# The last block's 24 input-projection blocks as three products of rounded parts and remainders

## What was changed

The 24 blocks become three products each. ScalarE rounds each block's weights two blocks ahead of TensorE, GpSimd makes the remainders, and the entry writes the normed operand as a rounded part, a remainder, and a plain copy for the gates' product. The rounded weights have homes in memory that is free at the time: from block 10 on there are two of them, so that block i + 2 can be rounded only after TensorE has used block i. The gates' product moves behind the first block; the decay, the gates' turning and the LRU steps are shifted a little against the blocks.

```diff
+        sides = lambda name, address: halves(at(f"block_high_{name}", KT, address))
+        self.block_high = {"conv": sides("conv", conv_at + 8 * tile), "branch": sides("branch", branch_at), "o": sides("o", proj_at + 8 * tile),
+                           "xl": sides("xl", proj_at + 16 * tile),
+                           "apart": [nc.alloc_sbuf_tensor_at(f"block_high_apart{q}", [P, KT, P], F32R, offset=address)[:, :, :]
+                                     for q, address in enumerate((silu_at, level_at))]}
+        self.plain = self.conv[:, 0:8, :]
...
+    elif stage == ("ffn2", 1):
+        scalar_block_round(X, m, S, i - len(FFN_ORDER))
...
+BLOCKS, VECTOR_ROUNDED = 24, ()
+def block_home(i):
+    return "conv" if i == 0 else ("o", "branch", "apart")[i % 3] if i < 10 else ("xl", "apart")[i % 2]
+def block_before(i):
+    return next((j for j in range(i - 1, -1, -1) if block_home(j) == block_home(i)), -1)
+def scalar_block_round(X, m, S, i):
+    b, before = RING.first["xl", 2] + i, block_before(i)
+    X.act.wait_ge(*S.loaded[b % SLOTS].at(b))
+    if i >= 2:
+        X.act.wait_ge(*S.used.at(RING.first["xl", 2] + before))
+    if i == 10:
+        X.act.wait_ge(*S.tap.at("lru", 3, KT - 1))
+    for q in range(2):
+        S.high.by(X.scalar.copy(m.block_high[block_home(i)][q], halves(m.raw[b % SLOTS])[q]), b, q)
...
+def pool_block_rest(X, m, S, i):
+    b = RING.first["xl", 2] + i
+    for q in range(2):
+        X.pool.wait_ge(*(S.high_dve if i in VECTOR_ROUNDED else S.high).at(b, q))
+        S.rest.by(X.gpsimd.tensor_tensor(halves(m.low[b % SLOTS])[q], halves(m.raw[b % SLOTS])[q],
+                                         m.block_high[block_home(i)][q].bitcast(F32), ALU.subtract), b, q)
...
-    x = m.operand
-    tensor_mlstm_gates(X, m, S)
-    finish(tensor_blocks(X, m, S, ("xl", 2), 4, x, S.out_act, plain_at(S, "norm1")))
-    tensor_gates_by_token(X, m, S)
     side = tensor_lru(X, m, S)
-    for name, n in (("lru_gate", 4), ("xm", 8), ("merge", 8)):
-        for _ in tensor_blocks(X, m, S, (name, 2), n, x, S.out_act):
+    for i in range(BLOCKS):
+        b, high = RING.first["xl", 2] + i, m.block_high[block_home(i)]
+        if i == 0:
+            tensor_entry_block(X, m, S, b, high, S.rest, "norm1")
+            tensor_mlstm_gates(X, m, S)
+        else:
+            tensor_split_block(X, m, S, b, high, S.rest, m.split_x)
+        X.free[b % BANKS] = [S.out_act.at(b)]
+        if i > 3:
             next(side, None)
+        if i == GATES_TURNED:
+            tensor_gates_by_token(X, m, S)
...
-    scalar_mlstm_gates(X, m, S)
-    finish(scalar_blocks(X, m, S, ("xl", 2), 4, m.XL))
-    scalar_gates_by_token(X, m, S)
     scalar_lru_decay(X, m, S)
     side = scalar_lru(X, m, S)
-    for name, n, tile in (("lru_gate", 4, m.LRU_GATE), ("xm", 8, m.XM), ("merge", 8, m.MERGE)):
-        for _ in scalar_blocks(X, m, S, (name, 2), n, tile):
+    tiles = [tile + 2 * i for tile, n in ((m.XL, 4), (m.LRU_GATE, 4), (m.XM, 8), (m.MERGE, 8)) for i in range(n)]
+    for i in range(BLOCKS):
+        ahead = i + AHEAD if i + AHEAD < BLOCKS and i + AHEAD not in VECTOR_ROUNDED else 0
+        if ahead and block_before(ahead) != i:
+            scalar_block_round(X, m, S, ahead)
+        scalar_take_block(X, m, S, first["xl", 2] + i, proj[:, tiles[i]:tiles[i] + 2, :])
+        if ahead and block_before(ahead) == i:
+            scalar_block_round(X, m, S, ahead)
+        if i == 0:
+            scalar_mlstm_gates(X, m, S)
+        if i == GATES_TURNED:
+            scalar_gates_by_token(X, m, S)
+        if i > 3:
             next(side, None)
...
+    vector_lru_decay(X, m, S)
     vector_mlstm_gates(X, m, S)
-    vector_gates_by_token(X, m, S)
-    vector_lru_decay(X, m, S)
-    w.wait_ge(*S.gates_act.at("exp_m"))
-    vector_split_rows(X, m, S.gates_dve, ("rows",), 4, slice(2, 6), slice(0, 4))
     w.wait_ge(*S.out_act.at(first["xl", 2] + 3))
     finish(vector_depthwise(X, S, "lru", lambda c: proj[:, m.XL + c, :], lambda c: proj[:, m.LRU_X + c, :],
                             lambda k, c: m.block_w[:, 56 + 8 * k + c:57 + 8 * k + c], 4, 2, range(KT),
                             bias=lambda c: m.block_w[:, 88 + c:89 + c]))
-    finish(vector_lru(X, m, S))
+    vector_gates_by_token(X, m, S)
+    w.wait_ge(*S.gates_act.at("exp_m"))
+    vector_split_rows(X, m, S.gates_dve, ("rows",), 4, slice(2, 6), slice(0, 4))
+    side = vector_lru(X, m, S)
+    for i in range(4, BLOCKS):
+        if i + AHEAD in VECTOR_ROUNDED:
+            vector_block_round(X, m, S, i + AHEAD)
+        next(side, None)
...
-    scalar_token_norm(X, m, S, "norm1", added_at(S, ("post2", LAYERS - 1)), m.y_tok)
-    scalar_plain(X, m, S, "norm1", first["xl", 2], m.block_w[:, 0:8], m.operand, (0, 2))
+    scalar_token_norm(X, m, S, "norm1", added_at(S, ("post2", LAYERS - 1)), m.operand_tok)
+    scalar_high(X, m, S, "norm1", first["xl", 2], m.block_w[:, 0:8])
+    scalar_plain(X, m, S, "norm1", first["xl", 2], m.block_w[:, 0:8], m.plain, range(4), split=True)
...
-    vector_normed_operand(X, m, S, "norm1", first["xl", 2], m.block_w[:, 0:8])
+    vector_token_norm(X, m, S, "norm1")
+    vector_low(X, m, S, "norm1", first["xl", 2], m.block_w[:, 0:8])
...
+    pool_block_rest(X, m, S, 0)
+    X.pool.wait_ge(*S.diagonal.at("norm1", 1))
+    for i in range(1, BLOCKS):
+        pool_block_rest(X, m, S, i)
```

More of the change, by code:

```diff
@@ L85, in __init__ @@
         self.high, self.low = s("weights_high"), s("weights_low")
+        self.high_dve = s("weights_high_by_dve")
         self.rest = s("weights_rest_by_pool")
@@ L186, in halves @@
 def halves(t):
-    return [t[:, :, q * P:(q + 1) * P] for q in range(2)]
+    return t if isinstance(t, list) else [t[:, :, q * P:(q + 1) * P] for q in range(2)]
 class Pair:
@@ L259, in __init__ @@
         self.split_merged = Pair(at("merged_hi", KT, proj_at), at("merged_lo", KT, branch_at))
+        silu_at = self.next_address()
         self.silu = sb("ffn_silu", [P, 2, NT])
@@ L416, in pool_mix_rest, with vector_block_round @@
                                          halves(mix_high(m, l, i))[q].bitcast(F32), ALU.subtract), b, q)
+BLOCKS, VECTOR_ROUNDED = 24, ()
[12 more added lines that the diff above has]
+        S.high.by(X.scalar.copy(m.block_high[block_home(i)][q], halves(m.raw[b % SLOTS])[q]), b, q)
+def vector_block_round(X, m, S, i):
+    b = RING.first["xl", 2] + i
+    X.dve.wait_ge(*S.loaded[b % SLOTS].at(b))
+    X.dve.wait_ge(*S.used.at(RING.first["xl", 2] + block_before(i)))
+    for q in range(2):
+        S.high_dve.by(X.vector.tensor_copy(m.block_high[block_home(i)][q], halves(m.raw[b % SLOTS])[q]), b, q)
+def pool_block_rest(X, m, S, i):
+    b = RING.first["xl", 2] + i
+    for q in range(2):
+        X.pool.wait_ge(*(S.high_dve if i in VECTOR_ROUNDED else S.high).at(b, q))
+        S.rest.by(X.gpsimd.tensor_tensor(halves(m.low[b % SLOTS])[q], halves(m.raw[b % SLOTS])[q],
+                                         m.block_high[block_home(i)][q].bitcast(F32), ALU.subtract), b, q)
 def out_high(m, i):
@@ L895, in split_taken @@
     for i, b in enumerate(turn_banks(first)):
-        X.free[b] = [S.plain_act.at(n, i) if n[0] == "mix" else S.x_low.at(n, i)]
+        X.free[b] = [S.plain_act.at(n, i) if n[0] == "mix" or n == "norm1" else S.x_low.at(n, i)]
 def split_at(S, n):
@@ L912, in scalar_plain @@
         S.plain_act.by(ins, n, i)
[L915 to L930, removed]
 def vector_rest_of(X, S, n, i, split, src):
@@ L1975, in tensor_mlstm_gates @@
     t, w = X.tensor, X.pe
-    ready = plain_at(S, "norm1")
     w.wait_ge(*S.heads_pool.at(2))
@@ L1979, in tensor_mlstm_gates @@
     for k in range(KT):
-        w.wait_ge(*ready[k // 2])
-        ins = t.matmul(m.bank[4][0:100, 0:NT], m.w_heads[:, k, :], m.operand[:, k, :], start=(k == 0), stop=(k == KT - 1))
+        w.wait_ge(*S.plain_act.at("norm1", k // 2))
+        ins = t.matmul(m.bank[4][0:100, 0:NT], m.w_heads[:, k, :], m.plain[:, k, :], start=(k == 0), stop=(k == KT - 1))
     S.gates_pe.by(ins, "logits")
@@ L2039, in sync_lru_weights @@
 def sync_lru_weights(X, m, S, io):
-    X.sp.wait_ge(*S.plain_dve.at("norm1", 3))
+    X.sp.wait_ge(*S.x_low.at("norm1", 3))
     for i, name in enumerate(("lru_w_r_2", "lru_w_i_2")):
@@ L2062, in tensor_lru @@
 def tensor_lru(X, m, S):
+    yield
     yield
@@ L2134, in vector_lru @@
             w.wait_ge(*A.at("a", d, n))
-            if d:
-                w.wait_ge(*V.at("scan", 0, 7))
+            w.wait_ge(*(V.at("scan", 0, 7) if d else S.used.at(RING.first["xl", 2] + 7)))
             V.by(v.tensor_tensor(A2[:, f, :], R[:, f, :], R[:, f, :], ALU.mult), "aa", d, n)
@@ L2430, in sync_block @@
     sync_rows(X, m, S, first["w_out", 2], io["w_out_2"], 0, (2, 3))
+GATES_TURNED = 5
 def tensor_block_two(X, m, S):
-    x = m.operand
-    tensor_mlstm_gates(X, m, S)
-    finish(tensor_blocks(X, m, S, ("xl", 2), 4, x, S.out_act, plain_at(S, "norm1")))
-    tensor_gates_by_token(X, m, S)
     side = tensor_lru(X, m, S)
```

(11 more changed lines are left out.)

## The program it belongs to

```python
h = rms_norm(x, norm1_g[l])
proj = jnp.einsum("bsd,de->bse", h, w_in[l])
xm, o_pre, gate_pre, xl, lru_gate, merge_pre = jnp.split(proj, split_points, axis=-1)
gate_pre = gate_pre + b_gates[l].astype(gate_pre.dtype)
y_m = mlstm_branch(xm, o_pre, gate_pre, ...)
y_l = lru_branch(xl, lru_gate, ...)
g_m, g_l = jnp.split(jax.nn.sigmoid(merge_pre), 2, axis=-1)
merged = g_m * (y_m @ w_branch_mlstm[l]) + g_l * (y_l @ w_branch_lru[l])
x = x + merged @ w_out[l]
x = x + peer(rms_norm(x, norm2_g[l]), ...)
```

## Baseline

| | |
|---|---|
| time, median of 3 runs | 2542.5 us (2541.46 to 2543.4) |
| the profiled execution's own time, its span | 2545.07 us, 2543.6 us |
| TensorE, weight loads | 2210.2 us (87%), 1884.7 us (74%) |
| VectorE, ScalarE, GpSimd | 1738.3 us (68%), 992.3 us (39%), 807.1 us (32%) |
| last block's plain blocks (L368) | from 1543.4 us to 1723.7 us of the span |
| chain that ended last, by engine | PE 63%, DVE 18%, POOL 8%, DMA 5%, issue 3%, ACT 2% |

### Its profile

The page is one execution under the profiler, slowest core; times in us unless marked ns, Lnnn a source line. Parts: engine busy times, 40 slices in busy tenths (PEclk is TensorE's granted clock), DMA queues, the critical chain, the costliest instruction groups (busy, mean ns, idle before and its releaser), DMA issues.

```text
span 2543.6 us, 34477 instructions
## 1 busy us (share of the span) xinstructions
PE 2210.2 (87%) x13768; PEld 1884.7 (74%) x13768; DVE 1738.3 (68%) x3312; ACT 992.3 (39%) x1607; POOL 807.1 (32%) x673
## 2 busy tenths in 40 slices
PE   8999999999999999999999999999998444444445
PEld 8999999899999999998889998888875111111111
DVE  6656895566556556895566557243569989899986
ACT  4446554564445346563555332443322111111111
POOL 1006871000000006871000000000037777777774
PEclk9999999999999999999999999999999777666678
DMA  7568994044555568993035555443469999999998
GB/s 245 185 173 144 189 179 136 25 129 167 184 188 175 183 165 157 175 188 130 18 126 170 187 182 163 131 137 112 162 218 408 419 419 419 419 420 418 420 419 330
DMA packets 316514, 560.29 MB, mean 220 GB/s; under 512 B 16313, under 2 KB 233411, under 8 KB 316355
## 3 DMA queue, kind: packets, MB, share of 16 engines
q1 hardware_dynamic: 242626, 289.63, 41.5%
q0 software_dynamic: 73728, 268.47, 26.0%
HBM read 557.00 MB, written 1.05 MB: 219 GB/s over the span
## 4 chain that ended last, share of the span: by engine, by line
PE 63%; DVE 18%; POOL 8%; DMA 5%; issue 3%; ACT 2%; SPq 0%; DVEq 0%; ACTq 0%; POOLq 0%
PE banks_to L945 11%; DVE banks_to L1159 7%; PE bank L459 6%; PE bank L460 6%; PE bank L461 6%; PE bank L368 6%; POOL proj L2889 5%; PE banks_and L368 3%; POOL weights L2889 3%; DMA weights<-in_peer_v,gdn_conv 3%; DMA proj<-in_peer_v,gdn_conv 2%; DVE proj L2898 2%; PE banks_and L459 2%; PE banks_and L460 2%; PE banks_and L461 2%
## 5 line engine op out<-in xcount | busy, mean ns | idle before, releaser
L415 POOL TENSOR_TENSOR weights_low<-weights,weights_high 128x1024 fp32r<-128x1024 f32 x128 | 306.0, 2424 | 649.7 <-ACT weights_high L378 630.5
L461 PE MATMUL bank<-operand_hi,weights_low 128*128 128x256 f32 x1744 | 492.0, 282 | 0.0
L459 PE MATMUL bank<-operand_hi,weights_high 128*128 128x256 f32 x1728 | 488.7, 283 | 0.3
L460 PE MATMUL bank<-operand_lo,weights_high 128*128 128x256 f32 x1728 | 487.4, 282 | 0.0
L378 ACT CAST weights_high<-weights 128x1024 fp32r<-128x1024 f32 x392 | 386.2, 1044 | 1.0 <-DMA weights<-in_ffn_w_in 1.0
L451 DVE TENSOR_TENSOR weights_low<-weights,weights_high 128x1024 fp32r<-128x1024 f32 x264 | 308.3, 1221 | 93.6 <-ACT weights_high L378 93.6
L461 PEld LDWEIGHTS bank<-operand_hi,weights_low 128*128 128x128 f32 x1744 | 330.5, 190 | 0.0
L459 PEld LDWEIGHTS bank<-operand_hi,weights_high 128*128 128x128 f32 x1728 | 327.1, 189 | 3.0 <-issue 0.8
L460 PEld LDWEIGHTS bank<-operand_lo,weights_high 128*128 128x128 f32 x1728 | 325.7, 188 | 1.2
L461 PE MATMUL banks_and<-operand_hi,weights_low 128*128 128x256 f32 x720 | 203.6, 283 | 0.0
L459 PE MATMUL banks_and<-operand_hi,weights_high 128*128 128x256 f32 x704 | 199.2, 283 | 0.3
(11 more groups left out here) (582 smaller groups left out, 4607.6 us busy)
## 6 DMA issues: line engine op xcount, KB each, us to landing
weights<-in_ffn_w_in SPq DMA_DIRECT2D x88, 1024.0 KB, 5.1
weights<-in_mix_w_in SPq DMA_DIRECT2D x64, 1024.0 KB, 12.7
weights<-in_ffn_w_out SPq DMA_DIRECT2D x44, 1024.0 KB, 5.0
weights<-in_w_in SPq DMA_DIRECT2D x24, 1024.0 KB, 5.4
weights<-in_cnv_w_o SPq DMA_DIRECT2D x8, 1024.0 KB, 6.2
weights<-in_gdn_w_o SPq DMA_DIRECT2D x8, 1024.0 KB, 5.1
weights<-in_mix_w_out SPq DMA_DIRECT2D x8, 1024.0 KB, 5.0
proj<-in_peer_w_q SPq DMA_DIRECT2D x5, 1024.0 KB, 11.4
```

The costliest lines, as they stand in the source:

```text
L415: S.rest.by(X.gpsimd.tensor_tensor(halves(m.low[b % SLOTS])[q], halves(m.raw[b % SLOTS])[q], halves(mix_high(m, l, i))[q].bitcast(F32), AL ...
L459: t.matmul(out, w_hi, x_hi, start=start, stop=False, skip_group_check=skip)
L460: t.matmul(out, w_hi, x_lo, start=False, stop=False, skip_group_check=skip)
L461: return t.matmul(out, w_lo, x_hi, start=False, stop=stop, skip_group_check=skip)
```

## A guess before measuring

TensorE was taken to bound the kernel through all 24 plain blocks. 2542.5 us less 28.5 us for faster blocks, plus 14 us of stall and 1 us at the entry, gave 2529 us, range 2517 to 2538 us.

## Measured

The kernel now needs 0.78% more time.

The changed kernel takes 2561.89 us (median of 8 runs, 2561.25 to 2563.8) where the kernel before takes 2541.79 us (median of 8 runs beside it, 2540.98 to 2545.02). The ratio is 1.0078, with a 95% interval of 1.0067 to 1.0089: slower by 20.1 us. The profiled execution has a span of 2560.6 us.

The account below looks back on a forecast made before the run.

Parts of the forecast that it names:

- Three products take 5.72 us a block instead of 6.91 us: TensorE's 24 plain blocks: three products, paced as in the feed-forward, give back 24 x 1.19 = 28.5 us.
- GpSimd needs 4.85 us a block: Two remainders of 2.42 us per block on GpSimd fit narrowly under TensorE's 5.72 us, so GpSimd keeps up.
- ScalarE's fixed order: Added roundings beside heavy LRU steps delay copies and stall TensorE: 3.6 us in first direction, 10.5 us in second, 14 together.
- The entry costs 1 us: At the entry, writing rounded part, remainder and plain copy costs perhaps 1 us.
- The convolution ahead of the mLSTM: It ends later against the blocks, but still before its product wants it; no time was added for it.
- The strongest way to the other side: GpSimd and ScalarE pace blocks 10 to 23 at 8.2 us each: some 2550 us; slower by over 0.2% had 0.07.

## Afterwards

### Why the prediction was wrong

Forecast were 2529 us, faster than before; measured were 2561.89 us against 2541.79 us, slower. **The main cause:** GpSimd's 48 subtractions of weights read SBUF, the on-chip memory of the kernel's tiles, beside VectorE's dependent instructions of the last block, and those with two sources in SBUF wait for a subtraction to end. A 4 x 512 instruction takes 2.5 to 2.8 us instead of 0.41 to 0.68 us. With the subtractions replaced by settings to zero of the same length, all waits kept, the kernel took 2527.92 us, 15.8 us under the kernel before instead of 20.1 us over it. So 35.9 us hang on the subtractions' reads, and 13.0 us of the gain of 28.8 us (24 x 1.20 us) stay lost without them.

- *Three products take 5.72 us a block instead of 6.91 us, 28.5 us over 24 blocks.* Right: undisturbed blocks followed each other at 5.71 us, and with no subtractions at all the kernel took 2521.38 us beside 2543.72 us for the kernel before.
- *GpSimd needs 4.85 us a block, which fits under 5.72 us.* This is the step that failed. It asked whether GpSimd keeps up, and it left VectorE's chains at their old durations: the sum has no term for what the subtractions do to VectorE, as if the two engines ran beside each other for free. VectorE's chain for the gates took 39.5 us (1549.4 to 1588.9 us) instead of 21.1 us (1543.7 to 1564.8 us), and TensorE stood still for 14.6 us at its end. With the subtractions left out for the six blocks beside this chain, 17.7 us came back; the wait of 14.6 us and the 2.7 us that the block behind it lost to a lower clock make 17.3 us. The rest of the loss that hangs on the subtractions lies in the LRU's steps, whose scans and products VectorE makes from two sources in SBUF as well.
- *ScalarE's fixed order, with two roundings more a block, costs 14 us of TensorE stall.* The mechanism is real. With GpSimd's reads gone and the roundings in place, TensorE's waits were 7.9 us in three pieces (2.2 us in the first direction and 5.7 us in the second, where 3.6 and 10.5 us were forecast), and some 5.5 us more were work at a lower clock behind them, of which the forecast had nothing. With the subtractions gone altogether 6.5 us of the gain were missing (28.8 - 22.3). That the 2527.92 us of the run with settings lie so near the forecast 2529 us is therefore in part luck: the stall was taken too long and the clock was left out. In the changed kernel TensorE's waits beside the LRU steps were 21.8 us (36.4 us in all less the 14.6 us at the gates), since ScalarE waits there for VectorE's steps, and these were stretched: four scans took up to 6.64 us instead of 2.44 us. With 19 of 24 roundings taken away and the subtractions kept, which could then start sooner, the kernel took 2561.45 us, no gain.
- *The entry costs 1 us.* It cost nothing: from the first turning of the normed rows to the first product that uses them went 3.84 us before and 3.59 us after.
- *The convolution ahead of the mLSTM ends late, but before its product wants it.* Nearly right: it ended at 1745.6 us, 6 us after the last block, and the product behind it waited 0.7 us.
- *The strongest way to the other side: GpSimd, with VectorE busy beside it, and ScalarE pace blocks 10 to 23 at 8.2 us each, 35 us over the forecast pace, about 2550 us.* Its size was near: these blocks lost some 31 us, 22 us of waits and 9 us at a lower clock. But it had the effect the wrong way round: the loss came in a few long waits behind VectorE's stretched steps and late roundings and not as an even pace of GpSimd, and for the 17.3 us at the gates' chain, before block 10, it had nothing.

The trace of the kernel before had the price in it, under the same helper line. This view of one line's instructions (count, min, median and max ns, first and last start) is of the kernel before:

```profile
L1059 DVE SCALAR_TENSOR_TENSOR head_rows<-head_rows x14: 411/2504/2515, 233.4 to 1004.1; 8x256 f32<-8x256 f32 x14
L1059 DVE SCALAR_TENSOR_TENSOR head_rows<-head_rows,q_decayed x7: 678/679/680, 1552.2 to 1556.5; 4x512 f32<-4x512 f32 x7
```

The 8 x 256 instructions of the first block's layers, with GpSimd subtracting beside them, take 2504 ns in the median and 411 ns at best. The 4 x 512 ones of the last block, with GpSimd idle, all take 0.68 us. A spread of six between least and median of one shape was the warning. VectorE's convolution of the first block's mixer runs beside the same subtractions at 0.47 us an instruction and could pass for a sign of safety; but one of its sources is in PSUM, the memory that TensorE writes to.

The Trainium skill has this rule on its page "SBUF — State Buffer", section "SBUF: two separate sides": VectorE and GpSimd share one pair of SBUF ports, and "The shared pair is an **exclusive lock**, not a bandwidth split"; it concerns VectorE instructions in a two-port mode, or with two inputs in SBUF where GpSimd's instruction reads SBUF. The runs agree: two-source instructions waited for subtractions (2.76 us for 4 x 512 elements) and not for settings (0.68 us), and the one-source TENSOR_SCALAR waited for both (eight of 128 x 256 elements took 8.77 us beside subtractions and 6.71 us beside settings instead of 2.68 us). That TENSOR_SCALAR ran in a two-port mode no run here shows.

### What to carry to other kernels

Before work moves to GpSimd, list what VectorE does in that stretch: each dependent VectorE instruction with two sources in SBUF, however small, can cost as much as one GpSimd instruction that reads SBUF (one of 128 x 16 elements took 2.32 us here instead of 0.18 us). In a chain these add up: nine instructions of 0.41 to 0.68 us, one of them with a single source, lost 18.4 us here (39.5 - 21.1 us). Price it from the trace by the least and the median duration of one shape; a wide spread where GpSimd is busy is the sign to look for. And ask which engine waits at the end of the chain that is stretched, since the engine that got the extra work is not the one that shows the loss.

### What the runs showed of the hardware that was not expected

- A two-source VectorE instruction beside GpSimd's subtractions took about as long as one whole subtraction: 2.77 us for 4 x 512 elements beside subtractions of 2.4 us, six times in a row. The two engines took turns, and GpSimd's own pieces grew from 2.42 to 2.8 us. A shorter GpSimd instruction should then cost a chain less; this was not tried.
- The wait can fall on either engine. Beside the 32 instructions of the LRU's convolution, which had begun first (12.1 us together, as long as in the kernel before), two subtractions took 15.46 us. But eight TENSOR_SCALARs of the convolution ahead of the mLSTM, which began while a subtraction ran, took 8.77 us instead of 2.68 us, and the next two subtractions took 4.84 us, as long as alone. What decides which engine goes next is not settled by these runs.
- GpSimd's settings to zero left VectorE's two-source instructions and scans alone (0.68 and 2.44 us), but not the one-source TENSOR_SCALAR (6.71 us for eight instead of 2.68 us).
- TensorE's clock costs on top of a wait: after 14.6 us of standing still the granted clock was 0.69 over the next 9 us, and a pass took 0.21 us instead of 0.12 us for 5.6 us of the 8.4 us of the next block, the lower of the clock's two levels (1.2 instead of 2.4 GHz).
